# Low parts of sixteen u tiles made ahead and kept in DRAM, a later load of x, and a rounding one tile less ahead

## The chip, the cores and the metric

One Trainium2 chip, one of its cores. The metric is the device time of one execution in microseconds (us), given as the median of several runs. TensorE (PE) does the matmuls, VectorE (DVE), ScalarE (ACT) and GpSimd (POOL) the elementwise work, and SyncE (SP) issues most of the DMAs. Each engine works through its own list of instructions in order and is held up by semaphores.

## The reference

One layer on 512 tokens of width 1024: a projection, two kinds of attention, an output projection and a norm, and then PEER, a layer of 16384 experts of which each token uses 16 for each of 8 heads:

```python
mixed = (gate_a * (y_a @ w_branch_diff) + gate_b * (y_b @ w_branch_dil)) @ w_out
x = layer_norm(ALPHA * x + mixed, ln1_g, ln1_b)
qb = (x @ w_q).reshape(TOKEN_BLOCK, PEER_HEADS, 2, PEER_DKEY)
s = einsum('thcd,hcnd->thcn', qb, sub_keys); s_top, i_top = top_k(s, 16)
# 256 candidate pairs per head, the best 16 of them: eidx, g = softmax(best)
h = gelu(einsum('td,thkd->thk', xb, u[eidx]))
ffn = einsum('thk,thkd->td', g * h, v[eidx])
x = layer_norm(ALPHA * x + ffn, ln2_g, ln2_b)
```

All is in float32.

## The kernel before

A matmul of float32 accuracy is made of three fast ones. Each operand is split into a high part, rounded by ScalarE (`whi`), and a low part, the operand less its high part (`wlo`), and `split` adds high x high, high x low and low x high.

**First projections.** Tiles n = 0 to 17, from weights of 1 MB a group (two tiles). ScalarE empties each tile's bank (`proj_evac`) and rounds the next group, POOL makes the group's low part. Then come the attention with the other projections, the mixing, the output projection, the norm and the queries (to 504 us), and the top-k of the key scores on VectorE.

**Experts.** 128 tiles of u and 128 of v, 512 KB each, in an order written out by hand (`SEQ`), whose positions are called steps. Steps 0 to 95 are u tiles. Steps 96 to 99 are u tiles too, from 100 to 154 u and v tiles alternate (154, which the change calls `LAST_U`, is the last u), and from 155 to 255 all are v tiles. For 352 tokens the dense path is taken: PE multiplies them with every u tile (24 matmuls of 352 columns), ScalarE takes the GELU (`hout`), the results wait in DRAM, VectorE multiplies them with the gates (`product`, `af`), ScalarE and VectorE split the product (`high_a`, `ahi`; `product_low`, `alo`), and PE multiplies them with the v tiles (18 matmuls of 512 columns a tile). The other 160 tokens take the rows of their experts by indirect DMA from POOL: 128 tokens with both rows (`gather`, `dots`, the GELU of the dots by `dots_gelu`, `sums`), two experts at each step of `SUM_STEPS`; 32 tokens with the u rows alone (`gather_u`, `dots_c` at `C_STEPS`).

**Selection and hot stage.** VectorE selects experts in four passes (`select`), which end before its step 40. The gates of the dense path are built by PE from one-hot matrices that VectorE writes in batches (`one_hots`). From `HOT0` to `HOT2` VectorE makes one or two batches a step, and PE, after tile s - 2, uses those of VectorE's step s (`HOT_LEAD` is 2). PE's two groups of matmuls for one batch are called quads here (L1743).

**How the engines follow each other at a step s.** Four buffers each hold a tile's raw, high and low part. SP loads raw tile s when the low part of tile s - 4 is made (`tile_load`). ScalarE's loop at s does in this order: the GELU of tile s, then `tile_high(s + 4)`, then it empties the banks of the quads, then `dots_gelu` for step s + 3 (it waits for VectorE's dots of that step), then `high_a` for the products of step s + 3 (it waits for these too). POOL makes the low parts of tiles 0 to 39 and VectorE those of the rest. VectorE's loop at s starts with the low part of tile s, then does the sums of step s - 1, the low parts of the products, the dots, the dots of the 32 tokens, the products and the one-hot batches. PE waits for the low part of tile s.

The load of x for the norm (2 MB, `x_n`) is issued on SP's queue ahead of projection group 9 and used at about 380 us.

Of the kernel before, what the change touches and what calls it, by code (L numbers as in the profile page):

```python
# [23 lines left out]
F32 = mybir.dt.float32  # L24
F32R = mybir.dt.float32r
# [32 lines left out]
NT = 128  # L58
# [27 lines left out]
FUSED = NT - FIRST_FUSED  # L86
LAG = 4
LAST = 5
POOL_ONLY = 40
EXP_STEP = 39  # L90
NORM_STEP = 43
PICKS_TILE = 42
PICKS_STEP = 46
HOT0, HOT1, HOT2 = 48, 86, 90
C_STEPS = [41, 42, 43, 44, 45, 47] + [49 + 3 * i for i in range(NCP - 6)]
C_TILE, C_STEP = 80, 80
HOT_LEAD = 2
GL_FIRST, GL_SECOND = 95, 99
LN2_STEP = 225
FIRST_NORM = (248, 249, 250, 252)  # L100
GATHER_TILE = 25
SEL_PARTS = 6
SUM_STEPS = [89, 91, 93, 95] + [97 + i * 59 // 29 for i in range(29)] + [156 + i * 94 // 31 for i in range(31)]
assert len(SUM_STEPS) == len(set(SUM_STEPS)) == NG // 2


# [21 lines left out]
for p in range(NT):  # L128
    at_step = U_POS[v_tile(p)] + 4 if p < FUSED else V_POS[p] - 1
    PRODUCT_STEP.append(max(PRODUCT_STEP[-1:] + [at_step]))  # L130


def products_in(step):
# [38 lines left out]
def program(nc, a):  # L172

    es = ExitStack()
    with es:
# [245 lines left out]
        pt_done, pt_out = sem("pt_done"), sem("pt_out")  # L421
        traw = [sem(f"traw{i}") for i in range(4)]
        tile_hi, low_pool, low_dve = sem("tile_hi"), sem("low_pool"), sem("low_dve")
        h_done, h_gelu = sem("h_done"), sem("h_gelu")
        h_stored = [sem(f"h_stored{i}") for i in range(4)]
        e_done, g_done, g_free = sem("e_done"), sem("g_done"), sem("g_free")
# [10 lines left out]

        def wait_low(engine, s):

            if s < POOL_ONLY:  # L440
                engine.wait_ge(low_pool, s + 1)
            else:
                engine.wait_ge(low_dve, s + 1 - POOL_ONLY)

        def wait_group(engine, g):

# [68 lines left out]
        def _(sp):  # L515
            def weights(g, src, cols=GC):
                if g >= 2:
                    wait_group(sp, g - 2)
                return sp.dma_start(raw[:, slot_of(g), 0:cols], src)
# [11 lines left out]
            sp.dma_start(bias_l[:, :, :], a["bias_l"]).then_inc(bias_l_in, 16)  # L531
            sp.dma_start(lam_in[:, :], a["diff_lambda"].partition_broadcast(P)).then_inc(lam_loaded, 16)

            sp.wait_ge(x_split_lo, KD)
            sp.dma_start(xn[:, :, :], a["x_n"]).then_inc(x_in, 16)
            for g in range(N_DIL, G_BR):
                weights(g, a["w_in"][g]).then_inc(raw_in[g % 2], 16)
                if g == G_DIFF + 3:
# [5 lines left out]
                    sp.dma_start(subg[:, :], a["subln_g"].partition_broadcast(P)).then_inc(consts_in, 16)  # L544
            for g in range(G_BR, G_WO):
                weights(g, a["w_br"][g - G_BR], 6 * 256).then_inc(raw_in[g % 2], 16)
            for g in range(G_WO, G_WQ):
                if g == G_WQ - 1:
                    sp.wait_ge(mix_lo, KD)
                    for i in range(N_EARLY):  # L550
                        sp.dma_start(qraw[i][:, :], a["w_q"][i]).then_inc(early_in[i], 16)
                weights(g, a["w_out"][:, 2 * (g - G_WO):2 * (g - G_WO) + 2, :].rearrange("p k n -> p (k n)")).then_inc(raw_in[g % 2], 16)
# [7 lines left out]
            def tile_load(s):  # L560

                if s == 2 * NT - 1:
                    sp.wait_ge(sum_done, NG)
                    sp.wait_ge(tile_hi, s - 3)
                elif s >= 4:
                    wait_low(sp, s - 4)
                else:
                    wait_group(sp, G_U - 2 + s // 2)
                kind, n = SEQ[s]
                src = a["u"][n] if kind == "u" else a["uv"][v_tile(n) * P:(v_tile(n) + 1) * P, D:2 * D]  # L570
                sp.dma_start(tile_bufs(s)[0], src).then_inc(traw[s % 4], 16)

            def h_store(n):

# [73 lines left out]
        def _(pool):  # L648
# [69 lines left out]
            for s in range(POOL_ONLY):  # L718
                tile_low(s)
                if s == GATHER_TILE:  # L720
                    pool.wait_ge(cidx_done, 1)
                    for g in range(CG):
                        nc.gpsimd.dma_start(cidx4[g * CT:(g + 1) * CT, :], cidx[CP:P, g * CT:(g + 1) * CT]).then_inc(cidx_in, 16)
                if s == GATHER_TILE + 1:
                    pool.wait_ge(cidx_in, 16 * CG)
                if GATHER_TILE < s <= GATHER_TILE + UVB:
                    gather_u(s - GATHER_TILE - 1)
            for j in range(UVB, NCP):
                gather_u(j)
            pool.wait_ge(idx_done, 1)  # L730
# [9 lines left out]
        def _(act):  # L740
# [46 lines left out]
            def high_next(g):  # L787
                if g < G_BR:
                    high(g)
                elif g < G_WO:  # L790
                    high(g, 6 * 256)

            for n in range(2 * N_DIL):
                proj_evac(n)
                if 1 <= n <= KD:
                    k = n - 1
                    act.wait_ge(x_split_hi, k + 1)
                    nc.scalar.activation(xphi[:, k, :].rearrange("p (r i) -> p r i", r=4), xhi[:, k, :].bitcast(F32).rearrange("p (i r) -> p r i", r=4), ACT.Copy).then_inc(perm_hi, 1)
# [142 lines left out]
            for s in range(2 * NT - 4):  # L941
                kind, n = SEQ[s]
                if kind == "u":
                    gelu(n)
                elif n < NT - LAST:
                    act.wait_ge(v_done, n + 1)
                tile_high(s + 4)
                for q in quads_after(s):
                    g_evac(q)
                if s == EXP_STEP:  # L950
                    act.wait_ge(sel_done, TC)
                    nc.scalar.activation(picks[:, 2, :, :], picks[:, 2, :, :], ACT.Exp).then_inc(exp_done, 1)
# [14 lines left out]
        def _(dve):  # L967
# [416 lines left out]
            for n, c in enumerate(SEL_ORDER):  # L1384
# [474 lines left out]
```

## Time and profile before

| | us |
|---|---|
| median of 3 runs | 1604.93 (1602.98 to 1606.12) |
| the profiled execution, its own time | 1601.73 |
| its span, first to last instruction | 1599.9 |
| first projections | 0 to 108 |
| u tiles from | 504 |
| hot stage, about | 690 to 904 |
| u and v tiles alternate | 955 to 1185 |
| v tiles alone | 1185 to 1592 |

The share of busy time on TensorE is 99%, but its matmuls overlap and their ends are modelled, so that the distance from start to start says more. The mean granted clock of TensorE is 0.997.

### The profile page before, as it was taken

The numbers are of one execution on the slowest core, as the hardware profiler recorded it, in microseconds if no ns is written. First come the engines' busy times: TensorE is split into PE (matmuls) and PEld (weight loads), VectorE is DVE, ScalarE is ACT, GpSimd is POOL, SyncE is SP. The second block draws the span as 40 slices with busy tenths as digits, with TensorE's granted clock in tenths as the row PEclk, the third lists the DMA queues.
The fourth block names the chain that finished last, engine by engine and source line by source line (L and its number), as shares of the span: only waits on it lengthen the run. The fifth ranks groups of instructions, "written<-read, shape, count | busy, mean of one in ns | idle before, by whom it ended". The sixth has DMA issues, their size and how long they took to land.

```text
span 1599.9 us, 24488 instructions
## 1 busy us (share of the span) xinstructions
PE 1578.9 (99%) x9566; PEld 1393.4 (87%) x9566; DVE 1276.5 (80%) x2390; ACT 630.1 (39%) x996; POOL 533.3 (33%) x261
## 2 busy tenths in 40 slices
PE   9999999999999999999999999999999999999998
PEld 7897977888989999989999998888878888888886
DVE  3024366345899999999998879999989999999997
ACT  5424345532222333445555333333334433434332
POOL 4433223351235789421010233333332232232200
PEclk9999999999999999999999999999999999999999
DMA  5332212135123669699998899999999999999972
GB/s 202 143 145 80 70 54 80 60 108 175 53 93 121 181 185 319 217 332 319 354 341 280 290 418 405 405 414 409 405 388 422 417 410 411 394 389 420 405 286 76
DMA packets 141633, 427.05 MB, mean 267 GB/s; under 512 B 11344, under 2 KB 73040, under 8 KB 120272
## 3 DMA queue, kind: packets, MB, share of 16 engines
q1 hardware_dynamic: 118224, 274.47, 47.5%
q0 software_dynamic: 23296, 151.04, 23.5%
q8 instruction: 76, 1.25, 0.3%
q14 instruction: 37, 0.30, 0.1%
HBM read 378.77 MB, written 46.14 MB: 266 GB/s over the span
## 4 chain that ended last, share of the span: by engine, by line
PE 62%; DVE 29%; DMA 4%; issue 3%; ACT 1%; POOL 0%; SPq 0%; DVEq 0%; ACTq 0%
PE bank L1437 19%; PE bank L1438 18%; PE bank L1439 18%; DVE acc L1311 4%; DVE uvb L1273 4%; DVE wlo L1265 3%; PE bank L1743 3%; DMA raw<-in_u 3%; DVE idx L1179 1%; DVE idx L1171 1%; DVE val L1170 1%; DVE val L1178 1%; DVE tmp L1172 1%; DVE cand L1214 1%; DMA raw<-in_uv 1%
## 5 line engine op out<-in xcount | busy, mean ns | idle before, releaser
L1437 PE MATMUL bank<-xhi,whi 128*128 128x352 f32 (+1 forms) x1408 | 488.5, 347 | 5.0 <-ACT hout L917 2.8
L1438 PE MATMUL bank<-xlo,whi 128*128 128x352 f32 (+1 forms) x1408 | 481.1, 342 | 0.0
L1439 PE MATMUL bank<-xhi,wlo 128*128 128x352 f32 (+1 forms) x1408 | 480.7, 341 | 0.0
L714 POOL DMA_INDIRECT uvb<-in_uv,eidx x128 | 212.1, 1657 | 551.5 <-DVE acc L1311 400.7
L896 ACT ACTIVATE whi<-raw 128x1024 fp32r<-128x1024 f32 x255 | 268.8, 1055 | 202.7 <-PE bank L1439 133.9
L1265 DVE TENSOR_TENSOR wlo<-raw,whi 128x1024 fp32r<-128x1024 f32 x215 | 262.6, 1222 | 52.9 <-ACT whi L896 52.6
L1437 PE MATMUL bank<-whi,ahi 128*128 128x512 f32 x762 | 300.1, 394 | 2.0 <-DVE wlo L1265 2.0
L1439 PE MATMUL bank<-whi,alo 128*128 128x512 f32 x762 | 297.4, 390 | 0.0
L1438 PE MATMUL bank<-wlo,ahi 128*128 128x512 f32 x762 | 297.2, 390 | 0.0
L1437 PEld LDWEIGHTS bank<-xhi,whi 128*128 128x128 f32 x1408 | 265.1, 188 | 22.2 <-DVE wlo L1265 4.4
L1439 PEld LDWEIGHTS bank<-xhi,wlo 128*128 128x128 f32 x1408 | 265.6, 189 | 15.4
L1438 PEld LDWEIGHTS bank<-xlo,whi 128*128 128x128 f32 x1408 | 265.7, 189 | 14.8
L658 POOL TENSOR_TENSOR wlo<-raw,whi 128x2048 fp32r<-128x2048 f32 (+1 forms) x33 | 149.3, 4525 | 296.8 <-ACT whi L745 261.5
L1437 PEld LDWEIGHTS bank<-whi,ahi 128*128 128x128 f32 x762 | 143.5, 188 | 38.0 <-DVE wlo L1265 8.8
L1439 PEld LDWEIGHTS bank<-whi,alo 128*128 128x128 f32 x762 | 143.4, 188 | 30.1
L1438 PEld LDWEIGHTS bank<-wlo,ahi 128*128 128x128 f32 x762 | 143.5, 188 | 28.9
L1311 DVE SCALAR_TENSOR_TENSOR acc<-uvb,hd,acc 128x1024 f32<-128x1024 f32 x127 | 163.2, 1285 | 4.5
L1273 DVE CUSTOM_DVE_ANT_0 uvb<-uvb,xn 128x1024 f32<-128x1024 f32 x128 | 151.4, 1221 | 0.0
L917 ACT ACTIVATE hout<-bank 128x352 f32<-128x352 f32 x128 | 59.0, 461 | 225.4 <-PE bank L1439 223.8
L692 POOL TENSOR_TENSOR wlo<-raw,whi 128x1024 fp32r<-128x1024 f32 x40 | 109.7, 2753 | 37.3 <-ACT whi L896 37.0
L939 ACT ACTIVATE ahi<-af 128x384 fp32r<-128x384 f32 x127 | 66.1, 521 | 131.4 <-DVE af L1349 131.3
L1356 DVE TENSOR_TENSOR alo<-af,ahi 128x384 fp32r<-128x384 f32 x127 | 70.2, 552 | 0.0
(225 smaller groups left out, 1858.8 us busy)
## 6 DMA issues: line engine op xcount, KB each, us to landing
raw<-in_u SPq DMA_DIRECT2D x128, 512.0 KB, 6.5
raw<-in_uv SPq DMA_DIRECT2D x127, 512.0 KB, 9.7
g_scratch<-stage SPq DMA_DIRECT2D x48, 512.0 KB, 6.8
gl<-g_scratch SPq DMA_DIRECT2D x32, 768.0 KB, 8.7
raw<-in_w_in SPq DMA_DIRECT2D x22, 1024.0 KB, 4.8
h_scratch<-hout SPq DMA_DIRECT2D x96, 192.0 KB, 5.4
hl<-h_scratch SPq DMA_DIRECT2D x24, 768.0 KB, 11.5
raw<-in_w_q SPq DMA_DIRECT2D x6, 1024.0 KB, 4.8
```

Source lines behind the costliest of these rows:

```text
L658: nc.gpsimd.tensor_tensor(wlo[:, s, 0:cols], raw[:, s, 0:cols], whi[:, s, 0:cols].bitcast(F32), ALU.subtract).then_inc(lo_done, 1)
L692: nc.gpsimd.tensor_tensor(wlo4[:, slot4(n), :], raw4[:, slot4(n), :], whi4[:, slot4(n), :].bitcast(F32), ALU.subtract).then_inc(low_pool, 1)
L714: nc.gpsimd.indirect_dma_start(out=uvb[:, r % UVB, :], out_offset=None, in_=a["uv"][:, :], in_offset=bass.IndirectOffsetOnAxis(ap=eidx[:, ...
L896: nc.scalar.activation(hi, r, ACT.Copy).then_inc(tile_hi, 1)
L939: nc.scalar.activation(a_bufs(t)[0], af[:, t % 4, :], ACT.Copy).then_inc(a_hi, 1)
L1265: V.tensor_tensor(lo, r, hi.bitcast(F32), ALU.subtract).then_inc(low_dve, 1)
L1273: V.tensor_tensor_reduce(out=u, in0=u, in1=xn[:, 0, :], scale=1.0, scalar=0.0, op0=ALU.mult, op1=ALU.add, accum_out=hd[:, k:k + 1]).then_i ...
L1311: V.scalar_tensor_tensor(acc[:, :], v, hd[:, k:k + 1], acc[:, :], ALU.mult, ALU.add).then_inc(sum_done, 1)
L1356: V.tensor_tensor(lo, af[:, p % 4, :], hi.bitcast(F32), ALU.subtract).then_inc(a_lo, 1)
L1437: mm(out, lh, rh, start=first, stop=False)
L1438: mm(out, lh, rl, start=False, stop=False)
L1439: return mm(out, ll, rh, start=False, stop=last)
```

## The change

ScalarE now rounds, from step 1 to 154, the tile of step s + 3, and from 154 on that of step s + 4. The place of the rounding in its list, ahead of the waits for VectorE, is the same. The low parts of u tiles 6 to 21 are made in the first projections: ScalarE loads each tile with a DMA of its own queue into a ring of six buffers, rounds it after `proj_evac`, VectorE subtracts, ScalarE's queue stores the low part to `lo_dram`, and VectorE waits for all stores before the attention. In the expert stage SP loads raw and low part of these tiles, the latter when tile s - 4 is multiplied. POOL makes the low parts of tiles 0 to 5 and 22 to 37, VectorE those from 38. VectorE's later work moves by three or four steps, two of the pairs of gathered experts go ahead of step 89, and POOL's first gathers stand three tiles apart. x for the norm is loaded behind the branch weights.

```diff
-POOL_ONLY = 40
-EXP_STEP = 39
-NORM_STEP = 43
-PICKS_TILE = 42
-PICKS_STEP = 46
-HOT0, HOT1, HOT2 = 48, 86, 90
-C_STEPS = [41, 42, 43, 44, 45, 47] + [49 + 3 * i for i in range(NCP - 6)]
+PRE_FIRST, PRE_END = 6, 22
+PRE_TURNS = list(range(1, 17))
+DVE_FIRST, DVE_LOW = 36, 38
+EXP_STEP = 36
+NORM_STEP = 39
+PICKS_TILE = 39
+PICKS_STEP = 43
+HOT0, HOT1, HOT2 = 45, 83, 87
+C_STEPS = [37, 38, 39, 40, 41, 43] + [46 + 3 * i for i in range(NCP - 6)]
...
-SUM_STEPS = [89, 91, 93, 95] + [97 + i * 59 // 29 for i in range(29)] + [156 + i * 94 // 31 for i in range(31)]
+SUM_STEPS = [85, 87, 89, 91, 93, 95] + [97 + i * 59 // 27 for i in range(27)] + [156 + i * 94 // 31 for i in range(31)]
...
-            sp.wait_ge(x_split_lo, KD)
-            sp.dma_start(xn[:, :, :], a["x_n"]).then_inc(x_in, 16)
...
             for g in range(G_BR, G_WO):
                 weights(g, a["w_br"][g - G_BR], 6 * 256).then_inc(raw_in[g % 2], 16)
+            sp.wait_ge(x_split_lo, KD)
+            sp.dma_start(xn[:, :, :], a["x_n"]).then_inc(x_in, 16)
...
+                elif PRE_FIRST <= s - 4 < PRE_END:
+                    sp.wait_ge(tile_hi, s - 3)
...
                 sp.dma_start(tile_bufs(s)[0], src).then_inc(traw[s % 4], 16)
+                if PRE_FIRST <= s < PRE_END:
+                    sp.wait_ge(h_done, s - 3)
+                    sp.dma_start(tile_bufs(s)[2].bitcast(F32), lo_dram[s - PRE_FIRST]).then_inc(lo_in[s % 4], 16)
...
+            for s in range(PRE_END, DVE_LOW):
+                tile_low(s)
+                if s >= 24 and s % 3 == 0 and (s - 24) // 3 < UVB:
+                    gather_u((s - 24) // 3)
...
+            def pre_turn(i):
+
+                if i >= 1:
+                    pre_store(i - 1)
+                if i + 2 < NPRE:
+                    pre_load(i + 2)
+                act.wait_ge(pre_in[i % 6], 16 * (i // 6 + 1))
+                nc.scalar.activation(pre_hi[:, :], pre_raw[:, i % 6, :], ACT.Copy).then_inc(pre_high, 1)
...
             for n in range(2 * N_DIL):
                 proj_evac(n)
+                if n == 0:
+                    pre_load(0)
+                    pre_load(1)
+                for i in range(NPRE):
+                    if PRE_TURNS[i] == n:
+                        pre_turn(i)
+                if n == PRE_TURNS[-1] + 1:
+                    pre_store(NPRE - 1)
...
-                tile_high(s + 4)
+                if 1 <= s <= LAST_U:
+                    tile_high(s + 3)
+                if s >= LAST_U:
+                    tile_high(s + 4)
...
+            for i in range(NPRE):
+                dve.wait_ge(pre_high, i + 1)
+                r = pre_raw[:, i % 6, :]
+                V.tensor_tensor(r, r, pre_hi[:, :].bitcast(F32), ALU.subtract).then_inc(pre_low, 1)
...
+            for i in range(6):
+                dve.wait_ge(pre_out[i], 16 * len(range(i, NPRE, 6)))
...
-            for s in range(POOL_ONLY, 2 * NT):
-                tile_low(s)
+            for s in range(DVE_FIRST, 2 * NT):
+                if s >= DVE_LOW:
+                    tile_low(s)
```

## Rows read from the trace of the kernel before

**Rows 1.** Windows: us of stretch, busy us (instructions) by engine, granted clock, DMA share, GB/s

```profile
504.00:591.00 87.00, 87.00 (x543) 87.00 (x542) 83.59 (x295) 33.26 (x46) 66.41 (x24) 1.00 0.61 181
591.00:704.00 113.00, 107.03 (x691) 105.25 (x690) 111.21 (x240) 43.63 (x61) 71.75 (x43) 1.00 0.82 279
704.00:905.00 201.00, 201.00 (x1723) 195.65 (x1722) 188.11 (x273) 100.83 (x173) 20.01 (x19) 1.00 0.93 310
905.00:971.00 66.00, 63.19 (x369) 61.48 (x368) 52.54 (x68) 23.05 (x40) 22.70 (x14) 0.97 1.03 411
971.00:1177.00 206.00, 205.74 (x1053) 180.66 (x1051) 202.74 (x275) 73.86 (x124) 79.66 (x51) 1.00 1.01 406
1177.00:1600.00 423.00, 413.99 (x1818) 342.38 (x1818) 386.17 (x555) 161.85 (x238) 100.47 (x58) 0.99 0.90 364
```

**Rows 2.** Timeline of the hot stage, PE: start, duration, line

```profile
744.25 1.09 PE L1743 MATMUL bank<-e1w,e 128*128 128x128 f16 x16
749.08 1.09 PE L1743 MATMUL bank<-e1w,e 128*128 128x128 f16 x16
```

**Rows 3.** Timeline of the hot stage, ScalarE

```profile
744.45 0.47 ACT L917 ACTIVATE hout<-bank 128x352 f32<-128x352 f32 x1 [2.44 <-PE bank L1439]
744.81 1.05 ACT L896 ACTIVATE whi<-raw 128x1024 fp32r<-128x1024 f32 x1
```

**Rows 4.** Timeline of the hot stage, VectorE

```profile
745.89 1.23 DVE L1265 TENSOR_TENSOR wlo<-raw,whi 128x1024 fp32r<-128x1024 f32 x1
747.03 0.69 DVE L1323 TENSOR_TENSOR e<-iota,pickT 128x1024 f16<-128x1024 f16 x1
...
748.97 0.68 DVE L1329 TENSOR_TENSOR e1w<-e1q,pickT 128x1024 f16<-128x1024 f16 x1
```

**Rows 5.** Timeline with u and v tiles in turn, VectorE

```profile
1011.19 1.22 DVE L1265 TENSOR_TENSOR wlo<-raw,whi 128x1024 fp32r<-128x1024 f32 x1
...
1012.80 1.22 DVE L1273 CUSTOM_DVE_ANT_0 uvb<-uvb,xn 128x1024 f32<-128x1024 f32 x1
...
1015.09 1.23 DVE L1265 TENSOR_TENSOR wlo<-raw,whi 128x1024 fp32r<-128x1024 f32 x1
...
1018.94 0.55 DVE L1349 TENSOR_TENSOR af<-hout,gl 128x384 f32<-128x384 f32 x1
1019.41 1.22 DVE L1265 TENSOR_TENSOR wlo<-raw,whi 128x1024 fp32r<-128x1024 f32 x1
```

**Rows 6.** The same stretch, ScalarE

```profile
1011.31 0.53 ACT L939 ACTIVATE ahi<-af 128x384 fp32r<-128x384 f32 x1 [2.65 <-DVE af L1349]
1011.74 0.45 ACT L917 ACTIVATE hout<-bank 128x352 f32<-128x352 f32 x1
1012.09 1.05 ACT L896 ACTIVATE whi<-raw 128x1024 fp32r<-128x1024 f32 x1
1015.21 0.20 ACT L932 ACTIVATE hgel<-hd 128x2 f32<-128x2 f32 x1 [2.07 <-DVE hd L1273]
1015.32 1.05 ACT L896 ACTIVATE whi<-raw 128x1024 fp32r<-128x1024 f32 x1
```

**Rows 7.** Windows around an idle stretch of PE

```profile
924.00:927.00 3.00, 0.35 (x2) 0.38 (x3) 1.99 (x2) 1.44 (x2) 0.00 (x0) 1.00 0.99 413
927.00:929.00 2.00, 2.00 (x10) 2.00 (x9) 1.53 (x4) 0.00 (x0) 0.00 (x0) 0.57 1.02 425
```

**Rows 8.** Page: low parts of weight groups on POOL

```profile
L658 POOL TENSOR_TENSOR wlo<-raw,whi 128x2048 fp32r<-128x2048 f32 (+1 forms) x33 | 149.3, 4525 | 296.8 <-ACT whi L745 261.5
```

**Rows 9.** Page: DMA issues, KB each, us to landing

```profile
raw<-in_u SPq DMA_DIRECT2D x128, 512.0 KB, 6.5
raw<-in_uv SPq DMA_DIRECT2D x127, 512.0 KB, 9.7
```

**Rows 10.** Timeline in the last selection pass, VectorE

```profile
621.30 13.32 DVE L1214 TENSOR_TENSOR cand<-val 128x128 f32<-128x128 f32 x7
```

**Rows 11.** The same stretch, POOL

```profile
622.48 14.41 POOL L692 TENSOR_TENSOR wlo<-raw,whi 128x1024 fp32r<-128x1024 f32 x6
```

More of the change, by code:

```diff
@@ L88 @@
 LAST = 5
-POOL_ONLY = 40
-EXP_STEP = 39
-NORM_STEP = 43
-PICKS_TILE = 42
-PICKS_STEP = 46
-HOT0, HOT1, HOT2 = 48, 86, 90
-C_STEPS = [41, 42, 43, 44, 45, 47] + [49 + 3 * i for i in range(NCP - 6)]
-C_TILE, C_STEP = 80, 80
+PRE_FIRST, PRE_END = 6, 22
+NPRE = PRE_END - PRE_FIRST
+PRE_TURNS = list(range(1, 17))
+assert len(PRE_TURNS) == NPRE
+DVE_FIRST, DVE_LOW = 36, 38
[5 more added lines that the diff above has]
+C_STEPS = [37, 38, 39, 40, 41, 43] + [46 + 3 * i for i in range(NCP - 6)]
+C_TILE, C_STEP = 77, 77
 HOT_LEAD = 2
-GL_FIRST, GL_SECOND = 95, 99
+GL_FIRST, GL_SECOND = 94, 98
 LN2_STEP = 225
 FIRST_NORM = (248, 249, 250, 252)
-GATHER_TILE = 25
 SEL_PARTS = 6
-SUM_STEPS = [89, 91, 93, 95] + [97 + i * 59 // 29 for i in range(29)] + [156 + i * 94 // 31 for i in range(31)]
+SUM_STEPS = [85, 87, 89, 91, 93, 95] + [97 + i * 59 // 27 for i in range(27)] + [156 + i * 94 // 31 for i in range(31)]
 assert len(SUM_STEPS) == len(set(SUM_STEPS)) == NG // 2
@@ L130 @@
     PRODUCT_STEP.append(max(PRODUCT_STEP[-1:] + [at_step]))
+LAST_U = U_POS[NT - 1]
 def products_in(step):
@@ L248, in program @@
         yblo = r3.buf("yblo", [P, 2, S], F32R)
+        r3.phase()
+        pre_raw = r3.buf("pre_raw", [P, 6, D])
+        pre_hi = r3.buf("pre_hi", [P, D], F32R)
         r1.phase()
@@ L387, in program @@
         g_dram = nc.dram_tensor("g_scratch", [NT // 4, P, SETS, 4, SET], F32, kind="Internal").ap()
+        lo_dram = nc.dram_tensor("lo_scratch", [NPRE, P, D], F32, kind="Internal").ap()
         def sem(name):
@@ L423, in program @@
         tile_hi, low_pool, low_dve = sem("tile_hi"), sem("low_pool"), sem("low_dve")
+        pre_in = [sem(f"pre_in{i}") for i in range(6)]
+        pre_out = [sem(f"pre_out{i}") for i in range(6)]
+        pre_high, pre_low = sem("pre_high"), sem("pre_low")
+        lo_in = [sem(f"lo_in{i}") for i in range(4)]
         h_done, h_gelu = sem("h_done"), sem("h_gelu")
@@ L438, in wait_low @@
         def wait_low(engine, s):
-            if s < POOL_ONLY:
+            if s < PRE_FIRST:
                 engine.wait_ge(low_pool, s + 1)
+            elif s < PRE_END:
+                engine.wait_ge(lo_in[s % 4], 16 * len([t for t in range(PRE_FIRST, s + 1) if t % 4 == s % 4]))
+            elif s < DVE_LOW:
+                engine.wait_ge(low_pool, s + 1 - NPRE)
             else:
-                engine.wait_ge(low_dve, s + 1 - POOL_ONLY)
+                engine.wait_ge(low_dve, s + 1 - DVE_LOW)
         def wait_group(engine, g):
@@ L716, in gather @@
                     in_offset=bass.IndirectOffsetOnAxis(ap=eidx[:, k:k + 1], axis=0)).then_inc(uv_in[r % UVB], 16)
-            for s in range(POOL_ONLY):
+            for s in range(PRE_FIRST):
                 tile_low(s)
[L720 to L727, printed above, removed]
+            pool.wait_ge(cidx_done, 1)
+            for g in range(CG):
+                nc.gpsimd.dma_start(cidx4[g * CT:(g + 1) * CT, :], cidx[CP:P, g * CT:(g + 1) * CT]).then_inc(cidx_in, 16)
+            pool.wait_ge(cidx_in, 16 * CG)
+            for s in range(PRE_END, DVE_LOW):
+                tile_low(s)
+                if s >= 24 and s % 3 == 0 and (s - 24) // 3 < UVB:
+                    gather_u((s - 24) // 3)
             for j in range(UVB, NCP):
@@ L791, in high_next, with pre_load, pre_store @@
                     high(g, 6 * 256)
+            def pre_load(i):
+                if i >= 6:
+                    act.wait_ge(pre_out[i % 6], 16 * (i // 6))
+                act.dma_start(pre_raw[:, i % 6, :], a["u"][PRE_FIRST + i]).then_inc(pre_in[i % 6], 16)
+            def pre_store(i):
+                act.wait_ge(pre_low, i + 1)
+                act.dma_start(lo_dram[i], pre_raw[:, i % 6, :]).then_inc(pre_out[i % 6], 16)
+            def pre_turn(i):
[5 more added lines that the diff above has]
+                nc.scalar.activation(pre_hi[:, :], pre_raw[:, i % 6, :], ACT.Copy).then_inc(pre_high, 1)
             for n in range(2 * N_DIL):
                 proj_evac(n)
+                if n == 0:
[6 more added lines that the diff above has]
+                    pre_store(NPRE - 1)
                 if 1 <= n <= KD:
```

## The prediction

> **What bounds the kernel now.** I read the page for the engines' shares, then windows by stage, then timelines of two engines side by side. The windows [rows 1] show PE busy all the time in three of six stretches, idle for 6.0 us of 113 in 591 to 704, for 2.8 of 66 in 905 to 971, and hardly at all after that. So PE sets the time nearly everywhere, and only what stalls it or frees it counts.
>
> A u tile takes PE 3.86 us: 543 matmuls at 24 a tile are 22.6 tiles in 87 us [rows 1]. A v tile takes 4.1 us: 1818 at 18 are 101 tiles in 414. In the hot stage the period is 4.83 us [rows 2], a tile and 0.96 of quads.
>
> Where u and v tiles alternate, VectorE is the bound. Its period from one low part to the one two later is 8.22 us (1011.19 to 1019.41 [rows 5]), while PE needs 7.96. The reader is to see in the list that each VectorE instruction follows the last: low part 1.14, `alo` 0.47, two dots 2.29, low part 1.13, sums 2.72, product 0.47. The windows of 971 to 1177 agree, 203 of 206 us busy. DMA is full there as well, at 406 GB/s. After an idle stretch of PE the granted clock is 0.57 in the next window, near the lower level, 1.2 GHz [rows 7]: about 2 us more go by there.
>
> What matters for this change is in two lists to be read beside each other [rows 5, 6]. ScalarE's loop at step s waits for VectorE's dots and products of step s + 3 before it goes on to s + 1. There `ahi` (1011.31 [rows 6]) follows a product, then come the GELU of a tile and the rounding of the tile four ahead (1012.09). But VectorE's next low part began at 1011.19 [rows 5], on a tile rounded one turn earlier. With four tiles ahead the two engines work on different steps. With three, VectorE's step s + 4 needs a rounding that ScalarE reaches only after it has waited for VectorE's step s + 3: the two take turns.
>
> **The change part by part.**
>
> *First projections.* Added: 16 roundings of 1.05 us on ScalarE [rows 3], 16 subtractions of 1.14 on VectorE [rows 4], 32 DMAs. A group's way is 0.6 to empty the bank (my estimate from the 0.47 of 352 columns [rows 3]), twice 1.05 to round, 4.5 on POOL [rows 8], together 7.2, while PE has 2 tiles of 5.4 us (24 matmuls at 4.1/18 us each [rows 1]), 10.9. The spare 3.7 us cover one of the added roundings, and one subtraction in POOL's way. I take 0, with 6 us as upper bound if one DMA wait (6.5 us [rows 9]) shows once. VectorE's wait for the last store is bounded by the same. The load of x goes where it has tens of us before its use: 0.
>
> The Trainium skill ("SBUF — State Buffer", Who interferes with whom) says that a VectorE instruction with two inputs in SBUF and a GpSimd instruction that reads SBUF block each other for a whole instruction. By this rule, which speaks against sixteen more such subtractions here, each could hold up POOL by its whole length; two in a group would add 2.3 us to 7.2, still under 10.9, and the sum stays.
>
> *Tiles 6 to 21.* SP issues raw tile s when PE has ended tile s - 5, since the low load of tile s - 1 stands before it on the queue and waits for that; its rounding is due after tile s - 3, 7.7 us later. A landing takes 6.5 us [rows 9]. Behind the wait stand the next raw load and the store of `hout`, and nobody needs these sooner. The stretch moved 181 GB/s and gets 0.5 MB per 3.86 us more, 317 in all, under the 406 that others sustain [rows 1]. If landings took the 9.7 us of the v tiles [rows 9], it would cost 2 us in each of 16 tiles, 32 in all; I take 0, as the DMA isn't full.
>
> *Selection.* POOL has nothing to subtract in tiles 6 to 21. The seven additions that took 13.32 us [rows 10] lie beside six low parts that POOL had in arrears after its gathers [rows 11]; spread gathers make no such arrears. VectorE should end selection at least 12 us earlier, its steps come 3 tiles (11.6 us) earlier. What PE can win is bounded by its idle time in that stretch: -6.0.
>
> *Hot stage, three ahead.* From the end of a tile (744.25 [rows 2]) it takes 0.20 to the GELU, 0.36 to the rounding, 1.08 to the low part, 1.14 to the first one-hot and 2.63 to the last one's end [rows 3, 4], at 749.66: 5.41, and some 0.05 until PE goes on. Before, that batch was wanted two periods later, 9.66. Now it is wanted after one, 4.83. So a plain step is late by 0.6; a late step puts PE back, so that the next is on time. With dots of the 32 tokens (2.29 more, as the dots of [rows 5]), at each third step, it is late by 2.9, less the stall before. That gives 0.6, 2.3, 0 and so on, 2.9 for three tiles. The 28 tiles with such dots: 27 us. Six steps with a second batch (44 batches in 38 steps): 2.63 less one set of quads, 1.7, half of it covered: 5. Tiles 43 to 45, the first batches, 0.6 and two double charges: 4. Tiles 73 to 86, 0.6 at every second: 4. The two pairs of gathered experts at 85 and 87, whose dots of 2.29 come before the batch: 4. In all +44. Lower bound 0.3 for each of 44 tiles, 13; upper bound 60, if double batches and dots never cover each other.
>
> *Steps 88 to 100.* For two tiles VectorE has two low parts, dots and sums, 7.3 us, and between dots and next low part it now waits for the GELU of the dots (0.1 and 0.2), that of the tile 0.36, and the rounding 1.05, with the gap 1.8. 9.1 against PE's 7.7, six times: +8. The stall of 905 to 971 goes into this, 2.8 idle and 2 of low clock: -5. Net +3, between -5 and +12, for DMA is full here.
>
> *Steps 101 to 154.* The low part of 1011.19 would now wait for the rounding at 1012.09, until 1013.15: 2.0 us. That of 1015.09 would wait for the one at 1015.32, until 1016.40: 1.3. A pair takes 8.22 + 3.3 = 11.5 us. Where the new `SUM_STEPS` puts dots on a product's step (10 of 25), only the 2.0 counts. VectorE's sum for 53 steps: low parts 53 x 1.14 = 60.4; products and their low parts 26.5 x 0.94 = 24.9; 25 pairs of experts at 5.0, 125; waits 26.5 x 2.0 + 15 x 1.3 = 72.5. That is 283 us. Before, these steps took 226 (a v tile after the 955 of the table, 959, to 1185), of which the pair of 8.22 us explains 218 and stalls that I don't follow the rest. +57. The two pairs of experts moved away would have saved 10 of VectorE's time; they are in the sum. Bounds: +35, if half of the waits overlap PE's, and +75.
>
> *After 154* four ahead is kept, and nothing changes: 0.
>
> Sum: 1599.9 - 6 + 44 + 3 + 57 = 1698. PE's idle stretches of 2.3 us or more in the hot stage may lower its clock as at 924 [rows 7], some of nine times at 2 us: +5, between 0 and 18. The span is 1703; the profiled run's own time is 1.8 longer than its span, and the median 3.2 above that: **1708 us**, 6.4% slower.
>
> The Trainium skill ("TensorE: Matmul & The Clock Gate", Architectural detail) says that ScalarE's and VectorE's queues are strictly in order. The order of ScalarE's list here [rows 6] is of this kind.
>
> **The rivals.**
>
> *Faster: the look-ahead is not what limits.* If VectorE, early by 3 tiles, never met a rounding that was late, PE would win the 6.0 of selection, 5 in steps 88 to 100, and 226 less 26.5 x 7.96, 15: 26 us, 1574. For it: in 704 to 905 VectorE is 94% busy and seldom waits. Against it: one period of look-ahead is 4.83, the chain 5.41. It decides if a period is longer than the chain, or if ScalarE could round before VectorE's dots. 0.04.
>
> *Only one of the two loops bites.* The hot one alone: 1599.9 - 6 + 44 - 5 - 11 + 5 = 1627. The later one alone: 1599.9 - 6 + 3 + 57 = 1654, 1659 with what lies around the span. 0.07.
>
> *The clock stays low.* In the later stretch PE would be idle 3.5 of 11.5 us. If that kept it at half speed, a pair would be 2 x 7.96 = 15.9, or less since a start-to-start has a fixed part, say 14.7: 26.5 x 3.2 = 85 more, 1793. Against it: VectorE and ScalarE set the pace, and PE has 3.5 us to lose. 0.06.
>
> *The loads of the low parts come late:* +32 at most, 1740, within the range. 0.05.
>
> *No difference*, gains and losses equal: 0.01.
>
> **How the numbers follow.** The forecast has 0.77. Its own range is from 1660 (the lower bounds 13 and 35 for the two loops would give 1655) to 1755 (upper bounds 60, 75 and 18 would give 1755). With the late low loads and part of the later loop alone the range is 1655 to 1770; the fast case, the hot loop alone and the low clock lie outside, with some tails. A measurement of this kernel tells about 0.2% from no change. Faster 0.04, same 0.01, slower 0.95.
>
> **What the profile after would show.** A period of low parts between 11 and 12 us in the alternating stretch, each VectorE low part idle before it on ScalarE's rounding (2.0 and 1.3 us); PE's quads in the hot stage waiting for one-hots (L1329's successor) in two of three tiles; in selection no addition of 13 us; in the projections no PE idle time; from 155 the same 4.1 us a tile. Wrong: a period of 8 us in the alternating stretch, or VectorE never waiting for a rounding there; or PE idle in tiles 6 to 21.

## The result: 1720 us, 7.2% slower than before

| | before | after |
|---|---|---|
| median of 4 runs, us | 1605.53 | 1720.07 |
| lowest and highest | 1602.98, 1606.83 | 1716.72, 1723.57 |
| profiled run, its span | 1601.7, 1599.9 | 1723.57, 1721.8 |

The ratio is 1.0723, with a 95% interval of 1.0702 to 1.0745. The forecast was 1708, within a range of 1655 to 1770.

The windows by stage of the changed kernel (columns as in [rows 1]) answer to [rows 1], with the borders moved to where the stages now lie.

```profile
504.00:650.00 146.00, 146.00 (x910) 146.00 (x909) 141.35 (x464) 54.75 (x77) 66.33 (x34) 1.00 0.82 271
650.00:683.00 33.00, 28.50 (x161) 27.90 (x160) 30.92 (x50) 10.71 (x16) 17.75 (x12) 0.90 0.80 307
683.00:960.00 277.00, 236.82 (x1865) 227.10 (x1866) 209.24 (x300) 112.43 (x187) 25.45 (x23) 0.94 0.81 255
960.00:1020.00 60.00, 54.28 (x318) 52.49 (x317) 46.38 (x60) 19.52 (x35) 21.91 (x12) 0.97 1.02 418
1020.00:1302.00 282.00, 232.40 (x1126) 198.45 (x1125) 211.84 (x283) 80.19 (x133) 73.57 (x50) 0.96 0.83 304
1302.00:1722.00 420.00, 412.20 (x1818) 340.67 (x1816) 384.37 (x553) 158.69 (x234) 100.37 (x57) 0.99 0.90 361
```

PE is no longer busy throughout in two places. In the hot stage it is idle for 40 of 277 us, and where u and v tiles alternate for 50 of 282. VectorE, at 203 of 206 us in that second stretch before [rows 1], is now busy for 212 of 282: both engines have spare time, which is the mark of a chain that goes from one to the other and back. DMA has fallen from 406 to 304 GB/s there. The last stretch is as it was.

Where the time went is told best by a ledger: the start of a tile's first matmul in this trace, less the same tile's start in the trace before.

| up to the start of | us late | in this part |
|---|---|---|
| u tile 22 | +0.1 | +0.1 |
| u tile 37 | -1.0 | -1.1 |
| u tile 40 | +6.1 | +7.1 |
| u tile 88, step 88 (quads just behind it) | +58.3 | +52.2 |
| u tile 101, step 102 | +62.0 | +3.7 |
| u tile 127, step 154 | +122.5 | +60.5 |
| last v tiles | +121.8 | -0.7 |

**Hot stage.** The timeline of PE, quads alone (start, duration, then the idle time before it and who ended it), answers to [rows 2]:

```profile
724.37 1.08 PE L1805 MATMUL bank<-e1w,e 128*128 128x128 f16 x16 [0.55 <-DVE e1w L1390]
726.90 1.08 PE L1805 MATMUL bank<-e1w,e 128*128 128x128 f16 x16 [1.45 <-DVE e1w L1390]
732.86 1.08 PE L1805 MATMUL bank<-e1w,e 128*128 128x128 f16 x16 [0.99 <-DVE e1w L1390]
737.68 1.09 PE L1805 MATMUL bank<-e1w,e 128*128 128x128 f16 x16
743.22 1.08 PE L1805 MATMUL bank<-e1w,e 128*128 128x128 f16 x16 [0.56 <-DVE e1w L1390]
750.34 1.74 PE L1805 MATMUL bank<-e1w,e 128*128 128x128 f16 x16 [2.14 <-DVE e1w L1390]
756.72 1.09 PE L1805 MATMUL bank<-e1w,e 128*128 128x128 f16 x16
762.26 1.08 PE L1805 MATMUL bank<-e1w,e 128*128 128x128 f16 x16 [0.56 <-DVE e1w L1390]
```

Read it as a rhythm of six tiles, from 724.37 to 762.26. In the three without a second batch the idle times are 0.56, 2.14 and none; in the other three they are 0.55, 1.45 before the second batch, 0.99 and none. That is 5.69 us idle in 37.89. Before, six such tiles took 29.88 us, and [rows 2] have no brackets. Of the other 2.3 us of the difference of 8.0 about 1.6 are lost to the clock behind the longest stall (below). The rest comes from the brackets, which count from the modelled end of the last matmul and so leave out some 0.15 us of each stall. The timeline of ScalarE and then of VectorE shows who is late (they answer to [rows 3, 4]):

```profile
743.06 1.05 ACT L948 ACTIVATE whi<-raw 128x1024 fp32r<-128x1024 f32 x1
...
744.14 1.23 DVE L1326 TENSOR_TENSOR wlo<-raw,whi 128x1024 fp32r<-128x1024 f32 x1 [1.07 <-ACT whi L948]
745.28 1.22 DVE L1344 CUSTOM_DVE_ANT_0 uvb<-uvb,x 128x1024 f32<-128x1024 f32 x1
...
747.57 0.69 DVE L1384 TENSOR_TENSOR e<-iota,pickT 128x1024 f16<-128x1024 f16 x1
...
749.51 0.68 DVE L1390 TENSOR_TENSOR e1w<-e1q,pickT 128x1024 f16<-128x1024 f16 x1
```

The low part waits for the rounding (744.14), two dots of the tokens come behind it (745.28), then the one-hots, whose last ends at 750.2. PE starts its quads at 750.34.

**u and v tiles in turn.** VectorE, then ScalarE; these answer to [rows 5, 6]:

```profile
1149.72 0.55 DVE L1410 TENSOR_TENSOR af<-hout,gl 128x384 f32<-128x384 f32 x1
...
1152.16 1.22 DVE L1326 TENSOR_TENSOR wlo<-raw,whi 128x1024 fp32r<-128x1024 f32 x1 [1.89 <-ACT whi L948]
...
1157.37 1.23 DVE L1326 TENSOR_TENSOR wlo<-raw,whi 128x1024 fp32r<-128x1024 f32 x1 [1.22 <-ACT whi L948]
...
1163.66 1.23 DVE L1326 TENSOR_TENSOR wlo<-raw,whi 128x1024 fp32r<-128x1024 f32 x1 [1.89 <-ACT whi L948]
```

```profile
1150.31 0.52 ACT L991 ACTIVATE ahi<-af 128x384 fp32r<-128x384 f32 x1 [4.47 <-DVE af L1410]
1150.74 0.45 ACT L969 ACTIVATE hout<-bank 128x352 f32<-128x352 f32 x1
1151.08 1.05 ACT L948 ACTIVATE whi<-raw 128x1024 fp32r<-128x1024 f32 x1
1156.18 0.20 ACT L984 ACTIVATE hgel<-hd 128x2 f32<-128x2 f32 x1 [4.05 <-DVE hd L1334]
1156.29 1.04 ACT L948 ACTIVATE whi<-raw 128x1024 fp32r<-128x1024 f32 x1
```

The rows are to be read across: VectorE's product ends at 1150.2, ScalarE's `ahi` follows it, then the rounding (1151.08 to 1152.13), and only then VectorE's low part (1152.16). The dots end, ScalarE's small GELU and its rounding follow (1156.29), then the next low part (1157.37). Each engine stands still while the other works. The period of two tiles is 11.50 us, against 8.22 before. Where the dots stand on a product's step, as from 1194.13 to 1204.32, it is 10.19.

The page's totals say the same. In its chain that ended last, VectorE has 35%, and the rounding of a tile, L948, alone 4%:

```profile
PE 53%; DVE 35%; ACT 5%; issue 5%; DMA 1%; POOL 0%; DVEq 0%; SPq 0%; ACTq 0%; POOLq 0%
```

The view of all waits (total us, times, longest) has, for the changed kernel:

```profile
ACT hgel L984 <- DVE hd L1334: 186.8, 45, 7.0
DVE wlo L1326 <- ACT whi L948: 175.8, 110, 5.5
PE bank L1805 <- DVE e1w L1390: 34.6, 29, 2.9
```

Before, the three were 73.7 us (36 times), 52.6 (47 times) and 3.7 (3 times).

**Clock.** Windows at one of PE's stalls and, in the last row, behind a later one; they answer to [rows 7]:

```profile
745.00:750.00 5.00, 3.19 (x20) 2.90 (x19) 4.97 (x9) 1.49 (x3) 1.77 (x2) 1.00 0.92 241
750.00:755.00 5.00, 4.66 (x30) 4.69 (x31) 3.82 (x6) 1.20 (x2) 0.40 (x1) 0.66 1.02 357
...
939.00:945.00 6.00, 5.43 (x48) 5.17 (x48) 5.89 (x9) 1.31 (x3) 2.89 (x2) 1.00 0.60 147
```

Behind 2.14 us of idle PE the granted clock is 0.66 on average, near the lower level, 1.2 GHz. That is also why the quads of 750.34 take 1.74 us and not 1.08. Not every stall does this: behind one of 2.99 us, which ended at 939.4, the granted clock stayed at 1.00 (last row), and so it did behind one of 2.15 us that ended at 829.8. From 683 to 960 the granted clock was at the lower level seven times, 30.7 us in all.

**Selection.** VectorE, then POOL (these answer to [rows 10, 11]):

```profile
597.32 4.89 DVE L1298 TENSOR_TENSOR picks<-sel,idf 128x128 f32<-128x128 f32 x1
...
632.82 4.78 DVE L1298 TENSOR_TENSOR picks<-sel,idf 128x128 f32<-128x128 f32 x1
...
651.28 0.29 DVE L1307 TENSOR_TENSOR picks<-sel,idf 128x128 f32<-128x128 f32 x1
...
651.81 0.29 DVE L1451 SCALAR_TENSOR_TENSOR eidx<-picks 128x128 uint32<-128x128 f32 x1
...
654.31 1.22 DVE L1326 TENSOR_TENSOR wlo<-raw,whi 128x1024 fp32r<-128x1024 f32 x1
```

```profile
597.28 4.78 POOL L716 TENSOR_TENSOR wlo<-raw,whi 128x1024 fp32r<-128x1024 f32 x2
...
632.68 7.19 POOL L716 TENSOR_TENSOR wlo<-raw,whi 128x1024 fp32r<-128x1024 f32 x3
```

The addition of 13.3 us is gone, but two operations of a like form, which take 0.29 us when alone (651.28), last 4.89 and 4.78. Each stands beside two whole low parts of POOL and ends some 0.15 us after the second. In the later case POOL's run has a third, and it lasts until 639.87, when the operation has long ended (637.60). The last instruction of selection, `eidx`, starts at 651.81; before, at 659.57. The first low part that VectorE makes itself is now that of tile 38, two tiles earlier than before, and it starts at 654.31 behind `eidx` and two dots. PE has waited for it since 651.3, 4.30 us, and goes on at the low clock.

### The profile page after: what moved, and what is told of

Its sections match the earlier page's. It is cut to its first block, busy times and chain, and to the rows that moved or that the text cites. A ratio compares the mean times of both kernels' runs of the same rounds, so it can differ in the third digit from the quotient of the medians.

```text
span 1721.8 us, 24556 instructions
## 1 busy us (share of the span) xinstructions
PE 1611.7 (94%) x9566; PEld 1414.0 (82%) x9566; DVE 1321.3 (77%) x2408; ACT 645.6 (37%) x1012; POOL 478.7 (28%) x243
## 4 chain that ended last, share of the span: by engine, by line
PE 53%; DVE 35%; ACT 5%; issue 5%; DMA 1%; POOL 0%; DVEq 0%; SPq 0%; ACTq 0%; POOLq 0%
PE bank L1499 16%; PE bank L1501 16%; PE bank L1500 16%; DVE acc L1372 5%; DVE uvb L1334 4%; DVE wlo L1326 4%; ACT whi L948 4%; PE bank L1805 2%; DVE uvb L1344 2%; DVE idx L1240 1%; DVE idx L1232 1%; ACT hout L969 1%; DVE val L1231 1%; DVE val L1239 1%; DVE tmp L1233 1%
## 5 line engine op out<-in xcount | busy, mean ns | idle before, releaser
L1499 PE MATMUL bank<-xhi,whi 128*128 128x352 f32 (+1 forms) x1408 | 496.0, 352 | 17.8 <-DVE wlo L1326 12.0
L1500 PE MATMUL bank<-xlo,whi 128*128 128x352 f32 (+1 forms) x1408 | 486.0, 345 | 0.0
L738 POOL DMA_INDIRECT uvb<-in_uv,eidx x128 | 208.4, 1628 | 666.0 <-DVE acc L1372 483.9
L948 ACT ACTIVATE whi<-raw 128x1024 fp32r<-128x1024 f32 x255 | 266.8, 1053 | 151.0 <-PE bank L1501 116.6
L1499 PEld LDWEIGHTS bank<-xhi,whi 128*128 128x128 f32 x1408 | 269.6, 192 | 41.2 <-DVE wlo L1326 18.5
L1500 PE MATMUL bank<-wlo,ahi 128*128 128x512 f32 x762 | 300.7, 395 | 0.0
L1501 PEld LDWEIGHTS bank<-xhi,wlo 128*128 128x128 f32 x1408 | 269.7, 192 | 15.6
L1500 PEld LDWEIGHTS bank<-xlo,whi 128*128 128x128 f32 x1408 | 270.0, 192 | 14.3
L969 ACT ACTIVATE hout<-bank 128x352 f32<-128x352 f32 x128 | 58.8, 460 | 240.7 <-PE bank L1501 196.1
L1805 PE MATMUL bank<-e1w,e 128*128 128x128 f16 (+1 forms) x768 | 57.7, 228 | 40.4 <-DVE e1w L1390 34.6
L1805 PEld LDWEIGHTS bank<-e1w,e 128*128 128x128 f16 x768 | 49.3, 101 | 50.2 <-issue 40.3
```

The costliest lines, as they stand in the source:

```text
L738: nc.gpsimd.indirect_dma_start(out=uvb[:, r % UVB, :], out_offset=None, in_=a["uv"][:, :], in_offset=bass.IndirectOffsetOnAxis(ap=eidx[:, ...
L948: nc.scalar.activation(hi, r, ACT.Copy).then_inc(tile_hi, 1)
L969: nc.scalar.activation(hout[:, n % 4, 0:DH], bank[6 + n % 2][:, 0:DH], ACT.Gelu).then_inc(h_gelu, 1)
L1499: mm(out, lh, rh, start=first, stop=False)
L1500: mm(out, lh, rl, start=False, stop=False)
L1501: return mm(out, ll, rh, start=False, stop=last)
```

## The experiments

All nine ran beside the kernel before. A median stands with its ratio to that kernel's and the 95% interval.

**1. The changed kernel with four tiles ahead everywhere.**

```diff
-                if 1 <= s <= LAST_U:
-                    tile_high(s + 3)
-                if s >= LAST_U:
-                    tile_high(s + 4)
+                tile_high(s + 4)
```

> The changed kernel with the rounding four tiles ahead everywhere, all else kept. Theory of the prediction (the shorter look-ahead costs the time in two loops): from 1720 go the 51 us that the hot stage lost and the 61 that the alternating steps lost, and their period falls from 8.22 to near 8.0, so about 1595 to 1605, since the late end of selection (7 us at u tiles 37 to 39) stays. Rival (the moved low parts, their DMAs and the moved steps cost the time): it stays above 1640.

Measured: 1593.34 us (1591.53 to 1594.34), 0.9931 (0.9914 to 0.9947). The whole loss hangs on this one edit, and the rest of the change is worth 11 us. The time is 2 us below what I expected. VectorE's and ScalarE's rows in the alternating stretch of this kernel:

```profile
1102.30 1.22 DVE L1323 TENSOR_TENSOR wlo<-raw,whi 128x1024 fp32r<-128x1024 f32 x1
...
1110.51 1.22 DVE L1323 TENSOR_TENSOR wlo<-raw,whi 128x1024 fp32r<-128x1024 f32 x1
```

```profile
1102.41 0.53 ACT L991 ACTIVATE ahi<-af 128x384 fp32r<-128x384 f32 x1 [0.27 <-DVE af L1407]
1102.85 0.45 ACT L969 ACTIVATE hout<-bank 128x352 f32<-128x352 f32 x1
1103.19 2.06 ACT L948 ACTIVATE whi<-raw 128x1024 fp32r<-128x1024 f32 x2
```

The low part of 1102.30 starts before ScalarE's roundings of 1103.19; there is no bracket behind it. The period is 8.21 us again, and not near 8.0 as I expected.

**2. The kernel before, with three ahead and nothing else of the change.**

```diff
-                tile_high(s + 4)
+                if 1 <= s <= U_POS[NT - 1]:
+                    tile_high(s + 3)
+                if s >= U_POS[NT - 1]:
+                    tile_high(s + 4)
```

> The kernel before with only the rounding changed to three tiles ahead from step 1 to 154. Theory of the prediction: the hot stage loses 45 to 50 us, and in the alternating steps the 27 pairs of experts all stand on odd steps, so that every period is 11.5 us: 26.5 x 3.3 = 87 more; together 1735 to 1745, slower than the whole change. Rival (the other parts carry a good part of the loss): under 1700.

Measured: 1746.25 us (1743.2 to 1752.43), 1.0892 (1.0863 to 1.0921). The edit alone costs more than the whole change, 142 us; VectorE waits 124 times for a rounding, 191.9 us in all. The rest of the change takes some of it back.

**3. Three ahead up to step 84, then four.**

```diff
-                if 1 <= s <= LAST_U:
+                if 1 <= s <= 84:
                     tile_high(s + 3)
-                if s >= LAST_U:
+                if s >= 84:
                     tile_high(s + 4)
```

> The changed kernel with three ahead to step 84 and four from there. Theory of the prediction: only the hot stage's loop is left, 51 us above the version with four ahead, about 1650; the period of the alternating steps is near 8.0. Rival (the lateness in the hot stage is what makes the later stage slow too): the period there stays near 10.5 and the time near 1700.

Measured: 1650.64 us (1643.34 to 1654.09), 1.0276 (1.0243 to 1.0308). The hot loop alone costs 57 us over experiment 1. Some 7 of them are a later end of selection: u tile 40 is at +6.3 us here and at -1.2 there (last table of this section).

**4. Four ahead everywhere, but from step 88 to the last u tile the rounding stands behind ScalarE's waits in its loop, not ahead of them.**

```diff
-                if 1 <= s <= LAST_U:
-                    tile_high(s + 3)
-                if s >= LAST_U:
+                if not 88 <= s <= LAST_U:
                     tile_high(s + 4)
...
+                if 88 <= s <= LAST_U:
+                    tile_high(s + 4)
```

> The changed kernel with four tiles ahead everywhere, but from step 88 to 154 the rounding stands at the end of ScalarE's turn, behind its waits for VectorE's dots and products of step s + 3. Theory of taking turns: the order alone costs nearly what three ahead costs; after dots VectorE waits 1.4 us for a rounding, after a product 1.7, so a period of 11.3 us with dots on odd steps and 9.9 on even ones, 45 to 55 us above the version with four ahead, about 1650. Rival (only the distance in tiles counts): no more than 5 us above it.

Measured: 1654.86 us (1652.8 to 1659.16), 1.0321 (1.03 to 1.0342). The same number of tiles ahead, and 61.5 us lost, where I expected 45 to 55. VectorE, then ScalarE of this kernel:

```profile
1102.55 1.23 DVE L1326 TENSOR_TENSOR wlo<-raw,whi 128x1024 fp32r<-128x1024 f32 x1 [1.22 <-ACT whi L948]
...
1108.55 1.23 DVE L1326 TENSOR_TENSOR wlo<-raw,whi 128x1024 fp32r<-128x1024 f32 x1 [1.59 <-ACT whi L948]
...
1113.75 1.23 DVE L1326 TENSOR_TENSOR wlo<-raw,whi 128x1024 fp32r<-128x1024 f32 x1 [1.22 <-ACT whi L948]
```

```profile
1101.37 0.20 ACT L984 ACTIVATE hgel<-hd 128x2 f32<-128x2 f32 x1 [3.70 <-DVE hd L1334]
1101.47 1.05 ACT L948 ACTIVATE whi<-raw 128x1024 fp32r<-128x1024 f32 x1
```

The turn-taking is that of the changed kernel: GELU, rounding, low part, with a period of 11.20 us. So it is not the count of tiles that matters, but whether a rounding stands in ScalarE's order before or behind a wait for VectorE's work of the turn before. Three ahead, and four ahead behind the wait, put it at the same place of the chain. The Trainium skill ("TensorE: Matmul & The Clock Gate", Architectural detail) says that ScalarE's and VectorE's queues are strictly in order; the trace agrees: the load of this rounding's tile had been issued at 1081.40, 20 us before, and the rounding started 0.1 us after the GELU ahead of it.

**5. Three ahead only from step 89 on.**

```diff
-                if 1 <= s <= LAST_U:
+                if s < 88:
+                    tile_high(s + 4)
+                elif 89 <= s <= LAST_U:
                     tile_high(s + 3)
```

> The changed kernel with four ahead to step 87 and three from 88 to 154. Theory: only the turn-taking of the later steps is left: 60 us above the version with four ahead for steps 101 to 154 and 2 to 5 for steps 88 to 100, about 1655 to 1660, with a period of 11.5 where dots stand on odd steps and 10.2 on even ones. Rival (the two losses are not additive): off that by more than 10 us.

Measured: 1664.95 us (1664.02 to 1670.46), 1.0391 (1.0374 to 1.0409), some 5 above the expected. In its profile `eidx` starts at 652.3 and tile 40 is 5.8 us late, though this kernel rounds four ahead in selection: so the delay at tiles 38 to 40 of the changed kernel isn't owed to the three ahead alone. By ratio the loops cost 3.5% (experiment 3 over 1) and 4.6% (5 over 1), together 8.1; the changed kernel is 8.0% above experiment 1. That sum counts the later end of selection twice, as both kernels have it. The ledger below is free of this: the hot stage loses 50.4 us in experiment 3 and 52.2 in the changed kernel, and from u tile 101 to 127 experiment 5 loses 60.6 and the changed kernel 60.5. So the two losses add, and neither hides the other.

**6. The changed kernel, with its first ten gathers one to a tile, from tile 23 on**, to take away POOL's runs of low parts in arrears.

```diff
-                if s >= 24 and s % 3 == 0 and (s - 24) // 3 < UVB:
-                    gather_u((s - 24) // 3)
+                if 23 <= s < 23 + 2 * UVB:
+                    gather_one(s - 23)
```

> The changed kernel (three ahead) with POOL's first ten gathers one to a tile, in tiles 23 to 32. Theory (VectorE's last two selection passes wait behind runs of POOL's instructions, low parts in arrears after two gathers): no wait of 4.8 us is left in the passes, selection ends 5 to 9 us earlier, PE's stall of 4.5 us at tile 38 and the slow clock behind it go: 5 to 7 us less, about 1713 to 1715. Rival (single low parts block as much): within 2 us of the changed kernel.

Measured: 1721.0 us (1716.61 to 1721.85), 1.0735 (1.0715 to 1.0755): no gain, against what I expected. Its `eidx` starts 3.4 us earlier, and tile 40 is on time to 0.6 us, yet a block has only moved. In the profiled runs it is 5.6 us ahead of the changed kernel at tile 40 and 2.2 at the end; the medians show none of it. VectorE, then POOL of this kernel:

```profile
630.44 5.91 DVE L1304 TENSOR_TENSOR picks<-sel,idf 128x128 f32<-128x128 f32 x1
636.38 1.23 DVE L1306 TENSOR_TENSOR prod<-ge,cstb 128x1920 bf16<-128x1920 bf16 x1
```

```profile
629.06 7.13 POOL L716 TENSOR_TENSOR wlo<-raw,whi 128x1024 fp32r<-128x1024 f32 x3
```

One operation stands until the third low part has ended, at 636.2.

**7. The same spread gathers on experiment 1.**

> Four ahead everywhere, and POOL's first ten gathers one to a tile, in tiles 23 to 32, instead of two to every third. Theory (in the version with four ahead the end of selection is early enough and off PE's path): the last two selection passes shorten by some us each, the time stays within 2 us of 1593. Rival (PE still waits for selection there): 3 to 7 us less.

Measured: 1595.16 us (1591.46 to 1599.47, six runs), 0.9949 (0.9933 to 0.9966). No gain either; `eidx` starts at 648.9, in experiment 1 at 643.4.

**8. Experiment 1 with the old steps for the sums.**

```diff
-SUM_STEPS = [85, 87, 89, 91, 93, 95] + [97 + i * 59 // 27 for i in range(27)] + ...
+SUM_STEPS = [89, 91, 93, 95] + [97 + i * 59 // 29 for i in range(29)] + ...
```

> Four ahead everywhere, with the steps of the gathered experts as before (29 pairs instead of 27 in steps 97 to 155, none ahead of 89). Theory (VectorE's load sets the alternating steps' period): the period is 8.22 again instead of near 8.0, 5 to 7 us more, about 1599. Rival (the gain of the version with four ahead comes from selection's earlier end): no change.

Measured: 1593.58 us (1589.24 to 1599.85, eight runs), 0.9947 (0.9926 to 0.9968): no difference, where I expected 6 us. Windows behind the hot stage, of experiment 1 and then of this kernel:

```profile
895.00:950.00 55.00, 49.11 (x288) 48.56 (x287) 39.26 (x49) 17.25 (x29) 21.94 (x12) 0.94 0.99 385
```

```profile
895.00:950.00 55.00, 54.89 (x342) 54.58 (x341) 47.54 (x62) 20.82 (x36) 20.33 (x12) 1.00 1.03 416
```

Experiment 1 loses 6 us of PE and some clock here, where DMA is all but full, and wins 5.2 us between u tiles 101 and 127, where VectorE is the bound; with the old steps PE loses nothing here and wins 1.5 there. The two earlier pairs of experts are paid for at one place and saved at another.

**9. Experiment 1 without the low parts made ahead** (and POOL makes all of 0 to 37; the other moves stay).

```diff
-PRE_FIRST, PRE_END = 6, 22
+PRE_FIRST, PRE_END = 22, 22
-PRE_TURNS = list(range(1, 17))
+PRE_TURNS = []
```

> Four ahead everywhere and all moved steps, but no low part is made ahead: POOL makes tiles 0 to 37 in the expert stage, the DRAM traffic is gone. Theory (the low parts ahead serve only to free selection from POOL): selection ends some 15 us later again, near 660, and holds PE up at tiles 38 to 45, which now come earlier in its schedule: 8 to 18 us more than with four ahead, 1601 to 1611. Rival (the load and store of 16 low parts costs as much as it brings): about 1593 or less.

Measured: 1605.96 us (1599.25 to 1617.1, twelve runs), 1.0027 (1.0002 to 1.0053). The runs fall into two groups, six of 1599.3 to 1600.5 and six of 1611.4 to 1617.1, so the median between them says little, and what sets them apart stays open. Over either group experiment 1 is faster, by nearly 7 and by some 19 us. As far as these medians tell, making low parts ahead is what the change has to offer; its size is not settled, as experiment 8, which makes them too, has three of eight runs at 1598.6 to 1599.9.

The starts of tiles tell the same, us after those of the kernel before:

| | u tile 40 | u tile 88 | u tile 101 | u tile 127 |
|---|---|---|---|---|
| changed kernel | +6.1 | +58.3 | +62.0 | +122.5 |
| 1, four ahead | -1.2 | -5.7 | -1.1 | -6.3 |
| 2, three alone | +3.6 | +52.5 | +55.0 | +142.4 |
| 3, three to 84 | +6.3 | +56.7 | +58.5 | +51.8 |
| 4, behind waits | -1.1 | -1.3 | +0.3 | +52.4 |
| 5, three from 89 | +5.8 | +3.2 | +7.8 | +68.4 |
| 6, three, spread | +0.6 | +53.9 | +58.8 | +119.4 |
| 8, old sums | -0.9 | -1.3 | -5.7 | -7.2 |
| 9, nothing ahead | +5.0 | +2.9 | +6.8 | +1.5 |

## Why the prediction was right, and where it missed

The mechanism, two engines taking turns when the rounding has one tile less of lead, was right. It was read in the rows of before, [rows 5, 6], and experiments 1, 2 and 4 show it: the edit taken back gives the time back, the edit alone costs the time, and another edit with the same place in the order has nearly the same period (11.20 against 11.50 us). Experiment 4 tries the order in the later loop alone; that the hot loop works in the same way rests on experiment 3 and on the rows. The time of 1708 is 12 us short, and the terms tell where.

- **First projections, 0:** right. PE is 0.1 us late at tile 22. The added roundings take the 1.05 us of [rows 3]. But the added subtractions take 2.31 in the middle and up to 4.81, not the 1.14 I counted. Of L1049, over the whole trace (shortest, middle and longest in ns, first and last start):

```profile
L1049 DVE TENSOR_TENSOR pre_raw<-pre_raw,pre_hi x16: 1225/2306/4808, 23.2 to 106.0; 128x1024 f32<-128x1024 f32 x16
```

  They lie beside POOL's low parts, and the spare time of PE's tiles covers them.
- **Tiles 6 to 21, 0:** right, -1.1 up to tile 37. DMA has room, and the rival of late loads didn't come.
- **Selection, -6:** this step failed; it was +7.1 up to tile 40. The prediction said that "spread gathers make no such arrears" and that VectorE would end at least 12 us earlier. It ended 7.8 earlier, two tiles are 7.7, and the dots lie ahead of tile 38's low part too. The arrears of six low parts are gone, but two in a row still hold VectorE. Experiment 6 shows that such a block moves when the gathers move. I took a form of the delay, the row of 13.3 us, for its cause. How late VectorE is varies from run to run: experiments 1, 4, 5 and 8 have the same instructions up to step 84, and in their profiled runs `eidx` starts at 643.4, 646.8, 652.3 and 647.0. Where POOL's instructions fall beside VectorE's differs between these traces; that this is the cause is not shown. With three ahead it starts at 651.8 in the changed kernel, 652.1 in experiment 3 and 648.4 in experiment 6. What part three ahead has is open; in experiment 2, which has nothing else of the change, u tile 37 is already 4.9 us late.
- **Hot stage, +44:** +52.2. The pattern of 0.6, 2.3 and 0 measured 0.56, 2.14 and 0. To split the sum, take the distances from start to start of PE's matmuls, one by one: an excess over the usual distance of more than 0.3 us is a stall. From 683 to 960 there are 31 stalls of 43.7 us in all, against two of 2.8 us before (neither count has the wait ahead of the first batch), so 41 more, near the forecast's 44. The seven stretches at the lower clock cost some 13 us, and there were none in the hot stage before. The term that was too small is that of the clock.
- **Steps 88 to 100, +3:** +3.7. The stall at full DMA moved and didn't go away: PE is idle for 5.7 us from 960 to 1020.
- **Steps 101 to 154, +57:** +60.5 from u tile 101 to 127, the last u. Waits of 1.89 and 1.22 us stood where 2.0 and 1.3 were forecast, periods of 11.50 and 10.19 where 11.5 and 10.2 were. Counted as above, it is 49.5 us of stalls, where there were none before, and six stretches at the lower clock, 20.5 us long together, which cost some 10. VectorE and ScalarE set the pace here, so most of the clock's share lies within their period and would be idle time without it.
- **After 154, 0:** -0.7.
- **Clock, +5, between 0 and 18:** this term was mis-sized. It was thought to be some of nine stretches at 2 us; seven came in the hot stage, some longer, and cost about 13. PE does fall towards half speed for a few us behind some of its stalls, but not for good: the windows' mean is 0.94 and 0.96. The rival of a clock that stays low, 1793, fell.

The parts add up to -1.1 + 7.1 + 52.2 + 3.7 + 60.5 - 0.7 = 121.7, against 103 forecast. Of the 18.7 us between them 13.1 are selection, 3.5 the later stretch and 3.2 the hot stage, where the clock took more than its term and the stalls less than theirs; the small parts give back 1.1. The median is only 12 above the forecast: the forecast put it 5 above its span, and it is 1.7 below the span of this profiled run, the slowest of the four.

The rivals fell one by one. "Faster: the look-ahead is not what limits" is refuted by experiment 2. "Only one of the two loops bites" is refuted by experiments 3 and 5. Its sizes held in part: the hot loop alone was priced at 1627 and measured 1650.64, with the lost selection in it; the later alone at 1659 and measured 1664.95, with the same loss.

The best version is experiment 1, 0.7% faster than before. Nothing tried here was measurably better: experiment 8 ties with it.

## What to carry to other kernels

Where two in-order engines feed each other in a loop, write their instructions side by side with the turn that each belongs to, and look at which side of its wait a producer's instruction stands. One turn of lead less, or the same instruction moved behind the wait, turns two parallel engines into a chain: here 3.3 us in each pair of tiles that had taken 8.2. Before a look-ahead is cut to save a buffer, compare one period of the loop with the chain through the other engine: here 5.4 against 4.8 us, and 7.7 where two dots came between, was enough to lose 52.

## What the hardware showed beside this

- VectorE's operation of 0.29 us with two operands in SBUF stood for 4.78 to 5.91 us beside low parts that POOL made one behind another. It ended some 0.15 us after one of them: after the second of two (602.21), the second of three (637.60) and, in experiment 6, the third of three (636.35), where it had started in the first. The Trainium skill ("SBUF — State Buffer", Who interferes with whom) says that such a pair of instructions block each other and the later to start waits for a whole one. The trace agrees that it blocks, but here it was held over two whole ones of 2.4 us each, and the measurement decides.
- PE idle for 2.14 us was already followed by the lower clock (0.66 in the next 5 us), while the clock stayed at 1.00 behind 2.99 us at 936 to 939, and the quads behind 0.55, 1.45 and 0.99 us at 724 to 733 kept their 1.08 us. The length of one stall did not decide it. The seven stretches at the lower clock took about 13 us in the hot stage.
- The windows at full DMA moved 385 to 418 GB/s, whichever kernel ran.
